# Block-diagonal recurrence steps, wide one-hot rows, a third token buffer and loads moved to earlier stages in a decoder layer

## What was changed

It makes the recurrence's state step one matmul of 128 partitions with a block-diagonal matrix (zeros written by GpSimd), and groups the output matmuls of a lane behind its eighth step. It loads the first weights of project during recur, the bias tiles during project, the output weights during merge into the place of `hT`, and route's constants and the first experts' weights during output. It builds the one-hot rows of route with wide operations, gives the gathers a third buffer, and tests once for second blocks. Buffers shared by stages are now allocated in `program`. The core of the diff:

```diff
 stage_recur
-        w_tok, gm, qd, rw, yt, ysq, yroot = xs, mt, moff, tinv, tinvT, mt, moff
+        w_tok, gm, qd, rw, yt, ysq, yroot = xs, an, moff, tinv, tinvT, mt, moff
 sync:
+            sy.wait_ge(raw_done, 6 * PAIRS)
+            for s in range(2):
+                sy.dma_start(m.wr[:, s, :], g.w_tiles[:, T_QKV + s, :]).then_inc(m.wp_in[s], 16)
 tensor, chain(p, c):
-                for j in range(2):
-                    ins = nc.tensor.matmul(ps[head(j), 3 * x + 1, o], gm[head(j), c, :], state[head(j), c, :],
-                                           start=True, stop=True)
-                ins.then_inc(chained, 1)
-                for j in range(2):
-                    ins = nc.tensor.matmul(ps[head(j), 3 * x, o], state[head(j), c, :], rw[head(j), c, :],
-                                           start=False, stop=(i == LANE_C - 1))
+                if i == 0:
+                    pe.wait_ge(lane[x]["cleared"], 2 * p + 2)
+                nc.tensor.matmul(ps[:, 3 * x + 1, o], gm[:, c, :, :].rearrange("p a t -> p (a t)"), state[:, c, :],
+                                 start=True, stop=True).then_inc(chained, 1)
+            def state_outputs(p, x):
+                for i, c, o in lane_cols(x):
+                    for j in range(2):
+                        ins = nc.tensor.matmul(ps[head(j), 3 * x, o], state[head(j), c, :], rw[head(j), c, :],
+                                               start=False, stop=(i == LANE_C - 1))
+                ins.then_inc(lane[x]["y_done"], 1)
 gpsimd, after level_masks(p):
+            def clear_other_head(p):
+                for x in range(LANES):
+                    pool.wait_ge(lane[x]["wu_done"], p + 1)
+                    for j in range(2):
+                        nc.gpsimd.memset(gm[head(j), chunks(x), 1 - j, :], 0.0).then_inc(lane[x]["cleared"], 1)
+                        pool.wait_ge(lane[x]["cleared"], 2 * p + j + 1)
 vector, state_parts(p, x):
-                v.tensor_tensor(gm[:, chunks(x), :], by_chunk(ps[:, 3 * x, :]), row(eye2[:], LANE_C), ALU.add)\
-                 .then_inc(s["parts_out"], 1)
+                for j in range(2):
+                    ins = v.tensor_tensor(gm[head(j), chunks(x), j, :], by_chunk(ps[head(j), 3 * x, :]),
+                                          row(eye2[head(j), :], LANE_C), ALU.add)
+                ins.then_inc(s["parts_out"], 1)
 stage_project (weights are read from m.wr; the bias tiles are loaded here at the end, not in stage_attend)
-            for s in range(2):
-                sy.dma_start(wslot[:, s, :], g.w_tiles[:, T_QKV + s, :]).then_inc(w_in[s], 16)
...
+            for dst, src in ((m.bias_cmp[:], g.bias_cmp), (m.bias[:], g.bias), (m.bias_win[:], g.bias_win)):
+                sy.dma_start(dst, src).then_inc(m.bias_in, 16)
 stage_merge, sync (wout = m.hT in stage_output, where these loads are gone)
+            sy.wait_ge(h_low, KT)
+            for k in range(KT):
+                sy.dma_start(m.hT[:, k, :], g.w_out[:, k, :]).then_inc(m.wout_in[k], 16)
 stage_output, sync, after the store of token tile t (the same loads are gone from stage_route)
+                if t == 0:
+                    load_route_constants(sy, g, m)
+                elif t <= W13_SLOTS:
+                    load_up(sy, g, m, t - 1, t - 1, m.w13_in[t - 1])
+                    load_down(sy, g, m, t - 1, t - 1, m.w2_in[t - 1])
+                elif t <= W2_SLOTS:
+                    load_down(sy, g, m, t - 1, t - 1, m.w2_in[t - 1])
 stage_route
+        @block.gpsimd
+        def _(pool):
+            for r in m.rows:
+                nc.gpsimd.memset(r[:], 0.0).then_inc(m.rows_clear, 1)
 tensor (OH_PART = 4):
             for n in range(2 * TT):
-                pe.wait_ge(oh_set, n + 1)
-                nc.tensor.matmul(ps[:, 2, 0:N_BLK], oh_lo[:, n % 2, :], oh_hi[:, n % 2, :], start=(n == 0),
-                                 stop=(n == 2 * TT - 1)).then_inc(oh_used, 1)
+                if n % OH_PART == 0:
+                    pe.wait_ge(oh_set, n // OH_PART + 1)
+                ins = nc.tensor.matmul(ps[:, 2, 0:N_BLK], oh_lo[:, n, :], oh_hi[:, n, :], start=(n == 0),
+                                       stop=(n == 2 * TT - 1))
+            ins.then_inc(oh_used, 1)
 vector:
+            step(v.tensor_tensor(oh_hi[:], places(2 * TT, N_BLK), which_of(0, 0, 2 * TT, N_BLK), ALU.is_equal))
             for a in range(2):
-                for t in range(TT):
-                    n = a * TT + t
-                    if n >= 2:
-                        dve.wait_ge(oh_used, n - 1)
-                    v.tensor_scalar(oh_hi[:, n % 2, :], iota[:, 0:N_BLK], hilo[:, 0, a, t:t + 1], tokid[:, t:t + 1],
-                                    ALU.is_equal, ALU.mult)
-                    v.tensor_scalar(oh_lo[:, n % 2, :], iota[:], hilo[:, 1, a, t:t + 1], None, ALU.is_equal)\
-                     .then_inc(oh_set, 1)
+                half = oh_hi[:, a * TT:(a + 1) * TT, :]
+                v.tensor_tensor(half, half, tokid[:].rearrange("p (t b) -> p t b", b=1).broadcast_to([P, TT, N_BLK]),
+                                ALU.mult)
+            for n in range(0, 2 * TT, OH_PART):
+                v.tensor_tensor(oh_lo[:, n:n + OH_PART, :], places(OH_PART, P), which_of(1, n, OH_PART, P),
+                                ALU.is_equal).then_inc(oh_set, 1)
 stage_experts (ROW_SLOTS = 3), gpsimd; the turns of the rows on TensorE follow with e % ROW_SLOTS
-                if e + 2 < N_EXP:
+                if e + ROW_SLOTS < N_EXP:
                     pool.wait_ge(main["turned"], e + 1)
-                    gather(rows[e % 2], m.ids[:, e + 2:e + 3], rows_in[e % 2])
+                    gather(rows[e % ROW_SLOTS], m.ids[:, e + ROW_SLOTS:e + ROW_SLOTS + 1], rows_in[e % ROW_SLOTS])
 every engine, at the end (GpSimd waits for its last stores after this, not before)
-            with nc.tensor.Fori(0, OVER) as b:
-                with nc.tensor.If(b < n_over):
+            with nc.tensor.If(n_over > 0):
+                with nc.tensor.Fori(0, OVER) as b:
```

More of the change, by code:

```diff
@@ L224 @@
                 "parts_done", "parts_out", "y_done", "y_out", "y_mean", "y_cent", "y_sq", "y_var", "y_ln", "y_root",
-                "bm_set")
+                "bm_set", "cleared")
 def stage_recur(nc, g, m):
@@ L1057, in stage_project @@
         cw1_v = [sem(f"cw1_v{f}") for f in range(2)]
-        w_in = [sem(f"w_in_p{s}") for s in range(2)]
+        w_in = m.wp_in
         tile_done, tile_out, vtok_done, vtok_out = sem("tile_done"), sem("tile_out"), sem("vtok_done"), sem("vtok_out")
@@ L1295, in stage_attend @@
         ps_o = psum("ps_o", [P, HALF])
[L1296 to L1298 removed]
+        bias, bias_win, bias_cmp = m.bias, m.bias_win, m.bias_cmp
         prob = sb("prob", [P, P_SLOTS, 2, S])
@@ L1678, in stage_output @@
         small_in = sem("small_in_o")
-        w_in = [sem(f"w_in_o{k}") for k in range(KT)]
+        w_in = m.wout_in
         x_in = [sem(f"x_in_o{t}") for t in range(TT)]
@@ L1688, in _ @@
         def _(sy):
[L1689 to L1692, removed]
+            for t in range(2):
+                sy.dma_start(m.x2[:, t, :], g.x[t * P:(t + 1) * P, :]).then_inc(x_in[t], 16)
             for dst, src in ((gffn[:], g.gffn), (wrt[:], g.w_rt), (brt[:], g.b_rt)):
@@ L1790, in _, with load_route_constants @@
             dve.wait_ge(logit_out, TT)
+N_ROUTE_CONST = 8
+OH_PART = 4
+def load_route_constants(sy, g, m):
+    for dst, src in ((m.iota[:], g.iota), (m.down[:], g.down), (m.before[:], g.before), (m.ones[:], g.ones),
+                     (m.tokid[:], g.tokid), (m.rowid[:], g.rowid), (m.first_slot[:], g.first_slot),
+                     (m.more[:], g.more)):
+        sy.dma_start(dst, src).then_inc(m.route_in, 16)
 def stage_route(nc, g, m):
@@ L1800, in stage_route @@
         ps = psum("ps_route", [P, 4, HALF])
[L1801 to L1806, removed]
+        iota, down, before, ones = m.iota, m.down, m.before, m.ones
+        tokid, rowid, first_slot, more = m.tokid, m.rowid, m.first_slot, m.more
         empty = sb("empty", [P, N_BLK])
-        first_slot = sb("first_slot", [P, N_EXP])
-        more = sb("more", [P, N_EXP, TT - 1])
         red = sb("red", [P, 8, TT])
@@ L1828, in stage_route @@
         hilo = sb("hilo", [P, 2, 2, TT])
[L1829 to L1832, removed]
+        oh_lo = sb("oh_lo", [P, 2 * TT, P])
+        oh_hi = sb("oh_hi", [P, 2 * TT, N_BLK])
+        const_in = m.route_in
+        vstep, shifted, exped, gap_set, exp2, asg_set, counted, oh_set, oh_used, ids_done = (
+            sem(n) for n in ("vstep_u", "shifted", "exped", "gap_set", "exp2", "asg_set", "counted",
                              "oh_set", "oh_used", "ids_done"))
-        N_CONST = 8
         block = ctx.enter_context(nc.Block())
[L1837 to L1845, removed]
+        @block.gpsimd
+        def _(pool):
+            for r in m.rows:
+                nc.gpsimd.memset(r[:], 0.0).then_inc(m.rows_clear, 1)
         @block.scalar
@@ L1968 @@
 W2_SLOTS = 4
+ROW_SLOTS = 3
```

(93 more changed lines are left out.)

71 lines of the change are left out of this document (20 added, 51 removed).

## The program it belongs to

```python
h = rms_norm(x, g_mix)
p = h @ w_in                                   # columns for both mixers and two merge gates
o_a = nsa_mixer(...)                           # compressed, selected and window attention, 8 heads of 64
o_b = rwkv7_mixer(...)                         # per token: state = state*w + sa x (kk*a) + v x k ; y = state @ r
x = x + (sigmoid(gate_a) * (o_a @ w_proj_a) + sigmoid(gate_b) * (o_b @ w_proj_b)) @ w_out
h2 = rms_norm(x, g_ffn)
g_star = argmax(h2 @ w_grp + b_grp)            # 4 groups of 8 experts; top 2 experts in the group
for each expert e: y = (silu(xb @ w1[e]) * (xb @ w3[e])) @ w2[e]
x = x + sum of the two gated y of each token
out = rms_norm(x, g_final)
```

## The kernel as it stood

| What | Before |
|---|---|
| time, median of 3 | 1923.43 us |
| the profiled execution: time / span | 1926.28 us / 1924.4 us |
| TensorE matmul busy | 1711.3 us (89%) |
| VectorE / ScalarE / GpSimd busy | 866.6 / 689.8 / 281.7 us |
| mean granted TensorE clock | 0.938 of full speed |
| recur: state matmuls L515, output matmuls L519, busy | 22.1 us, 19.0 us |
| recur: VectorE state step L949, 64 of them | 18.2 us, 284 ns each |
| recur: VectorE write of gm, L935, 8 of them | 5.5 us, 689 ns each |
| VectorE's first operation of attention waits for bias_cmp; issue / operation | 757.31 / 761.54 us |

### One profiled run, no edit

One profiled execution on the slowest core, in us unless ns is written; L12 is line 12 of the kernel. 1 busy time (PEld: TensorE's weight loads), 2 busy tenths in 40 slices (PEclk: granted clock), 3 DMA queues, 4 the chain that ended last, 5 costly groups with the idle time before them and its releaser, 6 DMA issues. The chain is left out here.

```text
span 1924.4 us, 31732 instructions
## 1 busy us (share of the span) xinstructions
PE 1711.3 (89%) x13188; PEld 1123.3 (58%) x13188; DVE 866.6 (45%) x1584; ACT 689.8 (36%) x1194; POOL 281.7 (15%) x160
## 2 busy tenths in 40 slices
PE   7899999999887997999999999998994699999960
PEld 3357567566773456666666667664553566666640
DVE  2445546354532062877883111110114566666636
ACT  3324243342421011776773111110111455555522
POOL 0012012021110040000001211210000133333313
PEclk8999999999888998999999999998995699999985
DMA  3000000100003045940000101104005589989817
GB/s 143 18 34 3 6 33 3 37 2 2 4 3 126 33 112 167 322 157 1 2 1 34 55 33 44 54 0 189 33 33 203 198 331 345 342 344 346 316 52 273
DMA packets 44121, 213.19 MB, mean 111 GB/s; under 512 B 10981, under 2 KB 17509, under 8 KB 33253
## 3 DMA queue, kind: packets, MB, share of 16 engines
q1 hardware_dynamic: 32468, 186.10, 26.8%
q0 software_dynamic: 11520, 25.19, 3.6%
HBM read 197.09 MB, written 49.81 MB: 128 GB/s over the span
## 5 line engine op out<-in xcount | busy, mean ns | idle before, releaser
L327 PE MATMUL ps_recur<-hT,wr 128*128 128x512 f32 x384 | 184.0, 617 | 11.8 <-DVE bk L866 9.5
L2260 DVE TENSOR_TENSOR we_lo<-w,we_hi 128x1024 fp32r<-128x1024 f32 x128 | 148.5, 1220 | 30.5 <-ACT we_hi L2176 30.5
L2176 ACT ACTIVATE we_hi<-w 128x1024 fp32r<-128x1024 f32 x128 | 125.0, 1050 | 30.8 <-PEq L100 25.6
L1123 PE MATMUL ps_proj<-hT,wslot_p 128*128 128x512 f32 x256 | 112.1, 601 | 12.1 <-DMA wslot_p<-in_w_tiles 12.1
L1656 DVE TENSOR_TENSOR sg<-ps_merge,sg 128x1024 f32<-128x1024 f32 x16 | 19.6, 1225 | 228.6 <-ACT sg L1627 228.6
L1711 PE MATMUL ps_out<-wout,mT 128*128 128x512 f32 x256 | 114.3, 607 | 7.9 <-DMA wout<-in_w_out 7.9
L327 PEld LDWEIGHTS ps_recur<-hT,wr 128*128 128x128 f32 x384 | 68.9, 192 | 86.0 <-issue 82.2
L2049 PE MATMUL ps_exp<-w,hidT 128*128 128x512 f32 x256 | 116.9, 600 | 1.2 <-ACT hidT L2186 1.2
L1641 POOL TENSOR_TENSOR wg_lo<-wg,wg_hi 128x1024 fp32r<-128x1024 f32 x16 | 41.5, 2620 | 479.8 <-ACT wg_hi L1621 479.8
L1627 ACT ACTIVATE sg<-ps_merge 128x1024 f32<-128x1024 f32 x16 | 16.4, 1024 | 246.1 <-PE ps_merge L1599 246.1
L801 POOL TENSOR_TENSOR moff<-mt,lvl 128x512 f32<-128x512 f32 x40 | 57.9, 1466 | 282.8 <-ACT mt L675 180.9
(11 more groups left out here) (323 smaller groups left out, 3158.5 us busy)
## 6 DMA issues: line engine op xcount, KB each, us to landing
w<-in_w SPq DMA_DIRECT2D x32, 2048.0 KB, 10.4
w<-in_w SPq DMA_DIRECT2D x32, 1024.0 KB, 9.3
y_rows<-in_zeros SPq DMA_DIRECT2D x47, 512.0 KB, 24.0
wg<-in_w_tiles SPq DMA_DIRECT2D x8, 1024.0 KB, 4.7
wr<-in_w_tiles SPq DMA_DIRECT2D x4, 1536.0 KB, 6.8
hT<-in_xT SPq DMA_DIRECT2D x8, 512.0 KB, 6.8
wslot_p<-in_w_tiles SPq DMA_DIRECT2D x8, 512.0 KB, 3.6
wab<-in_w_ab SPq DMA_DIRECT2D x8, 512.0 KB, 3.5
```

Of the source, the lines that this page charges most:

```text
L327: ins = nc.tensor.matmul(ps[:, 6 + h, :], m.wr[:, t, k * P:(k + 1) * P], m.hT[:, k, half(h)], start=(k == 0), stop=(k == KT - 1))
L1123: ins = nc.tensor.matmul(ps[:, 2 * s + h, :], wslot[:, s, k * P:(k + 1) * P], m.hT[:, k, half(h)], start=(k == 0), stop=(k == KT - 1))
L2176: nc.scalar.activation(both(w_hi[ring][:]), both(raw_unit(s, u)), ACT.Copy).then_inc(q["hi_set"], 1)
L2260: v.tensor_tensor(both(w_lo[ring][:]), both(raw_unit(s, u)), both(w_hi[ring][:]), ALU.subtract)\
```

## On the chip

New time over old: 0.976, so faster.

| What | Before | After |
|---|---|---|
| time, median (range, runs) | 1923.63 us (1923.33 to 1928.48, 4) | 1879.09 us (1877.62 to 1879.62, 4) |
| ratio after / before, 95% interval | | 0.976 [0.975, 0.978] |
| the profiled execution: time / span | 1926.28 / 1924.4 us | 1879.58 / 1877.8 us |
| TensorE matmul busy | 1711.3 us (89%) | 1700.9 us (91%) |
| VectorE / ScalarE / GpSimd busy | 866.6 / 689.8 / 281.7 us | 869.7 / 690.7 / 291.8 us |

The account below looks back on a forecast made before the run. TensorE, busy 89% of the span, was taken to bound most of the kernel; idle time removed, 5 + 3.5 + 3 + 3 + 9 + 5.4 + 5 + 12 + 3, about 49 us, takes 1923.4 to 1875 us, range 1860 to 1892.

Parts of the forecast that it names:

- Third buffer: Expert stage: eleven later gather waits sum to 13.9 us; one more expert of time per gather returns 9 us.
- The slow case: Experts: overloaded DMA engines bring weights 1.6 us late on each of 31 experts, ending at 1933 us; chance of slower 0.03.
- End of the experts: After the last expert: one test instead of fifteen cuts GpSimd's 17.12 us idle to about 5, 12 us back.
- One-hot rows: Route: six wide VectorE operations need about 4.5 us where the loop took 9.6, 5 us back.
- Recurrence: Recurrence: one full-array matmul replaces two small ones per chunk and outputs leave the chain, net 3 us.
- Projection: Start of projection: its weights held TensorE for 12.1 us, partly the stage change; loading them ahead returns 5 us.
- output: Output stage: its weights held TensorE for 7.9 us; loading them ahead returns 3.5 us.
- attention: Start of attention: bias tiles loaded early return about 3 us.
- route constants: Start of route: VectorE's first operation waited 6.49 us for constants; 5.4 us back.
- the first gather: Start of the experts: the first token gather ended a 9.1 us wait; cleared buffers and loaded weights return 3 us.

## Looking back

### Why the total was nearly right, and which steps were not

The forecast was 1875 us, in a range of 1860 to 1892; 1879.1 was measured. Four of its nine terms missed, three of them by half or more, and that the total still came within 4 us is luck: the misses mostly cancelled. The main cause of the gain is the third token buffer. Put alone into the kernel before, it took 18.0 us off the time (1906.2 against 1924.2 on one chip) and shortened the stretch from the third expert's turn to the last's from 308.85 to 290.58 us; taken out of the changed kernel, it cost 22 us (1901.2 against 1879.1; two kernels with three buffers that ran on the same chip as this one took 1877.3 and 1877.6). The other gains are the end of the experts, 7.7 us, route, 7.0 (constants loaded earlier and wide one-hot rows), and loads moved ahead: projection 4.3, output 3.7, attention 3.2, the first experts 2.0.

**Third buffer: 9 of the 13.9 us of later gather waits expected, since the DMA engines were 92% busy; 18.3 measured. Missed.** The third buffer took away all 13.9 us of waits and more. The step that failed is the discount for busy DMA engines: what counted was whether the slowest landing fits between a gather's issue and its need. GpSimd issues the gather into a freed buffer only behind the store of an expert's output. GpSimd's timeline in the kernel before:

```profile
1676.19 2.04 POOL L2081 DMA_INDIRECT y_rows<-y,dst  x1 [5.67 <-DVE y L2274]
1678.53 1.98 POOL L2076 DMA_INDIRECT rows<-h_rows,ids  x1 [0.30 <-issue]
```

and TensorE's, where those rows are turned:

```profile
1670.03 1.03 PE L2025 MATMUL ps_exp<-ident,rows 128*128 128x128 f32 x8
1680.05 1.04 PE L2025 MATMUL ps_exp<-ident,rows 128*128 128x128 f32 x8
...
1692.85 1.25 PE L2025 MATMUL ps_exp<-ident,rows 128*128 128x128 f32 x8 [2.61 <-DMA rows<-h_rows,ids]
1693.89 5.17 PE L2049 MATMUL ps_exp<-w,hidT 128*128 128x512 f32 x8
```

The turn that frees the buffer began at 1670.03, the gather into it at 1678.53, 8.5 us later, and the rows were wanted at 1690.24 (1692.85 less the wait of 2.61): 11.7 us from issue to need. The gathers' time from issue to landing, before and then after:

```profile
DMA to landing us min/median/max: 4.7/10.9/14.6
DMA to landing us min/median/max: 5.5/14.7/15.8
```

Before, the median lies below those 11.7 us and the longest above, so some experts waited and some did not. With three buffers there is one expert more, some 21.5 us from issue to need, and not one later gather waits, though the landings have grown to 14.7 us in the median and 15.8 at most. "92% busy" was no wall: two windows after the change run at a share of 0.94 and 0.97, with 364 and 379 GB/s and TensorE busy 40.00 of 40.00 us. The HBM Reference of the Trainium skill (section Specifications (TRN2)) says that a core streaming alone gets well above its share of about 358 GB/s, to some 425; the trace agrees as far as it goes: 379 lies above that share and below the 425. Of the other 4.4 us, beside the 13.9 of waits, 1.6 are clock: behind the longest wait the clock was granted at 0.91 over 20 us, and eight matmuls of the down projection took 5.17 us instead of 3.60. It is the only such fall in that stretch; the remaining 2.8 us lie in tenths around the waits (the interval that ends in the longest wait is 12.80 us, 2.78 over the undisturbed 10.02, where the wait shows 2.61) and are not split further. Two windows of the kernel before, the wait and what follows:

```profile
1673.00:1693.00 20.00, 17.39 (x73) 12.40 (x72) 12.92 (x14) 10.84 (x14) 8.03 (x4) 1.00 0.94 350
1693.00:1713.00 20.00, 20.00 (x76) 13.45 (x76) 11.45 (x13) 11.27 (x15) 6.06 (x3) 0.91 0.82 328
```

So this wait of 2.6 us cost some 4.3. The slow case that was named, weights late by 1.6 us on each expert and 1933 us in the end, did not come: an interval between turns is 10.02 us, with no wait for weights.

**End of the experts: 12 us expected, from an idle of 17.12 to about 5; 7.7 measured. Missed.** GpSimd's idle there fell only to 9.40 us. With the fifteen tests for second blocks put back, and GpSimd's wait for its last stores ahead of them, the kernel took 1885.0 us, 5.9 more, and the stage's end 7.4 more (18.65 us from the last matmul against 11.3). With the one remaining test taken away instead, the end stayed at 11.26 us. So the tests, together with the place of that wait, had cost about 7.4 us and the one costs nothing; the step that failed is the "about 5" for what is left. Some 9.4 us pass from the end of GpSimd's last issue of a store to the first gather, and the landing is the smaller part of them: the trace has that store landed 3.2 us after its issue began, at 1827.0, in the kernel before too. Another 6.4 us pass from there to the stage's end (1833.45) and 0.7 to the gather. No row shows what fills the 6.4 us; the change of stage is what is left.

**One-hot rows: 5 us expected, from 9.6 to about 4.5 on VectorE; 1.6 measured. Missed.** VectorE's own part came out as forecast, 4.31 us, though by seven wide operations and not the six that were counted. But the 16 placing matmuls (32 instructions) had run beside the small operations, one behind each pair. Now TensorE gets its first rows at 1475.94 and needs 7.06 us for all, at a granted clock of 0.50 (0.50 before too, when this was hidden), and VectorE waits 3.70 us for it: first one-hot operation to the first use of the result was 11.46 us and is 9.82. The forecast counted the engine that was improved and left out the one that it feeds. The page TensorE: Matmul & The Clock Gate of the Trainium skill (section What's actually happening) has 1.2 GHz as the default level of an engine that has been idle; the trace agrees: TensorE had stood idle 11.18 us ahead of these matmuls, and they ran at a granted clock of 0.50, which is 1.2 GHz.

**Recurrence: 3 us expected; nothing measured** (585.50 us before and 585.28 after, up to project). **Missed.** With the old chain put back the changed kernel took 1877.3 us, no different from 1879.1. The new chain gains 2.2 us in the first pair and 1.1 to 2.0 in the second, where other matmuls run between the steps and a step starts every 1.08 us instead of 1.43. It gives this back in the last pair, where no projections run between the steps: from its first step to its last output it took 20.8 to 21.2 us in four kernels, and the old chain 14.7 to 16.4 in three. There the one matmul of 128 partitions takes 0.43 us where the pair of 64-row matmuls took 0.33, so a step is 0.81 us instead of 0.72 (1.07 instead of 0.87 at half clock), and the outputs, hidden between steps before, stand behind them. With the outputs put back between the steps in the last pair alone its chain took 19.4 us: the grouping is worth 1.4 to 1.8 us of the loss, and the longer step remained, 3.0 us over the slowest of the old ones, which ran at half clock from its sixth step on as well. The forecast named the outputs but not the longer step, which is the part that failed. One cost it had too small: it allowed 0.5 us a pair for the split write of the matrix and the clearing, and TensorE now waits 0.80 us in each pair for VectorE just ahead of the chain (3.2 us in four), where it did not wait before. The clock fell after four or five steps of the new chain and five or six of the old; that this comes from the chain is not shown.

The page TensorE: Matmul & The Clock Gate of the Trainium skill (Part 3: Packing small matmuls) says that matmuls on separate tiles of the array run concurrently; the trace agrees, as the four instructions of two 64x64 matmuls took 0.33 us together where a single one takes 0.22. So joining them saved no matmul time here. The size of the net stays unsharp: the old chain's recurrence took 521.1 to 524.5 us in three kernels, and the new one's 520.1 to 524.8 in four.

**The loads moved ahead.** Projection 5 expected, 4.3 measured; output 3.5 and 3.7; attention 3 and 3.2; route constants 5.4 and 5.4; the first gather 3 and 2.0. These were nearest; only the first gather was a third too high. Each was read as a wait less what the change of stage keeps (in attention TensorE's waits for `prob_c`, which had summed to 9.9 us, are 6.7), and what stays (7.9 us at projection, 4.2 at output, 6.9 at the first rows) is no wait for weights. They were not run one by one; that each gain comes from its own load is read from the two traces.

In sum the steps measure 4.3 + 3.2 + 3.7 + 5.4 + 1.6 + 2.0 + 18.3 + 7.7 = 46.2 us; with 0.2 up to the projection and 0.2 in combine it is 46.6, where 49 had been forecast: 9.3 us too little at the gathers, 12 too much at the other steps.

### What to carry to other kernels

A wait for a transfer is measured against the time from its issue to its need, not against the DMA engines' busy share: where the slowest landing is longer than that time, and shorter than it with one more buffer, the buffer can take away all of the wait, and with it the clock that the wait cost. When many small operations are joined into wide ones on one engine, cost the engine that consumed them one by one too, at the clock that it gets after standing idle. Price a dependent chain where it runs alone as well: a form that wins while other work fills the gaps can lose there just as much. A total that comes out near the forecast says little of its terms; here only the stage table and the kernels with one part changed did.

### What the runs showed of the hardware

- With a third buffer the gathers landed later, and this did not matter: 10.9 us in the median at about 347 GB/s with two buffers, 14.7 at 364 to 379 with three, with TensorE busy 40.00 of 40.00 us in both windows shown. Whether the traffic or the one more gather under way delays them, no run tells.
- Two 64x64 state matmuls of 64 columns in float32 on separate halves of the partitions (four instructions) took 0.33 us at full clock and 0.48 at half; one of 128x128 with the same 64 columns (two instructions) took 0.43 and 0.69.
- Fifteen turns with a test in each, none of them taken, with GpSimd's wait for its last stores ahead of them, cost 7.4 us at a stage's end where all engines meet; one test around them, with that wait behind it, cost less than 0.1.
- The last store of the experts landed 3.2 us after its issue began, and the next stage started 6.4 us after that landing.
- The last pair of heads of the recurrence took between 94.2 and 96.7 us with the old chain, with a granted clock of 0.84 to 0.90, and between 98.4 and 101.6 with the new one, at 0.87 to 0.82. The whole recurrence, with the same new chain, took 520.1 us in one kernel and 524.8 in another. Differences of under 5 us between whole kernels here must be placed in a stage before they are believed.
